# Sample state updates between a chunk's halves, and v norm passes behind the score copies, in a two-layer hybrid decoder step

## The edit

The matmuls of the state update and of the squares' sums move on TensorE from the end of a chunk to the place between the halves of the next one. VectorE's state update moves to just behind the first low part of that next chunk. ScalarE's squares wait for the sample outputs to be added (a new semaphore) and no longer for the state update. The closing passes of the v norm move on VectorE from `i` = 7 to `i` = 8, where they stand behind that chunk's copies of the scores.

```diff
+    NORMED_AT = LN_AT + 2
...
                 split_high(c + AHEAD, 0)
                 if SAMPLE_AT < i <= SAMPLE_AT + H:
                     hd = i - SAMPLE_AT - 1
-                    act.wait_ge(s0_ready, H * L + hd + 1)
+                    act.wait_ge(oadd_ready, H * L + hd + 1)
                     if hd >= 2:
                         act.wait_ge(ostat_psum, H * L + hd - 1)
                     fn(sq[:, hd % 2, :], Q[:, hd], ACT.Square).then_inc(osq_ready, 1)
...
                 split_low(c + AHEAD, 0)
+                if SAMPLE_AT < i <= SAMPLE_AT + H:
+                    hd = i - SAMPLE_AT - 1
+                    dve.wait_ge(su_psum, H * L + hd + 1)
+                    st = s0[hd]
+                    for b in range(NSEQ):
+                        ins = v.scalar_tensor_tensor(out=st[:, b], in0=st[:, b], scalar=el[:, hd, NPC + b:NPC + b + 1],
+                                                     in1=bank[4 + b // 4][:, 128 * (b % 4):128 * (b % 4) + 128],
+                                                     op0=ALU.mult, op1=ALU.add)
+                    ins.then_inc(s0_ready, 1)
...
-                if i == LN_AT + 1:
+                if i == NORMED_AT:
                     dve.wait_ge(layer_in, 64 * (L + 1))
...
                     dve.wait_ge(so_psum, H * L + hd + 1)
                     dve.wait_ge(o_ready, H * L + hd + 1)
-                    link(v.tensor_tensor(Q[:, hd, TP:T], Q[:, hd, TP:T], bank[6][:, 0:64], ALU.add))
-                    dve.wait_ge(su_psum, H * L + hd + 1)
-                    st = s0[hd]
-                    for b in range(NSEQ):
-                        ...
-                    ins.then_inc(s0_ready, 1)
+                    v.tensor_tensor(Q[:, hd, TP:T], Q[:, hd, TP:T], bank[6][:, 0:64], ALU.add).then_inc(oadd_ready, 1)
...
+            def sample_update(hd, L=L):
+                cs = slice(128 * hd, 128 * hd + 128)
+                pe.wait_ge(vex_ready, H * L + hd + 1)
+                if hd:
+                    pe.wait_ge(s0_ready, H * L + hd)
+                for n in range(0, HS, 2):
+                    for b in (0, 1):
+                        bs = slice(HROWS * b, HROWS * b + HROWS)
+                        ins = mm(bank[4 + b][:, 128 * n:128 * n + 256], kdt[bs, PAIRS, cs], vex[bs, n:n + 2, :],
+                                 start=True, stop=True)
+                ins.then_inc(su_psum, 1)
+                pe.wait_ge(osq_ready, H * L + hd + 1)
+                for t, (s0_, _) in enumerate(STAT):
+                    n = NT * hd + t
+                    ins = mm(bank[7][:, n:n + 1], sq[:, hd % 2, s0_:s0_ + 128], ones[:, 0:1], start=True, stop=True)
+                ins.then_inc(ostat_psum, 1)
...
+                meanwhile = None
+                if SAMPLE_AT < i <= SAMPLE_AT + H:
+                    def meanwhile(hd=i - SAMPLE_AT - 1):
+                        sample_update(hd)
+                elif i == B_AT:
+                    meanwhile = spread_out
...
                     products(L, sec, c, (2 * part, 2 * part + 1), True, True, xh, xl,
-                             between=spread_out if i == B_AT else None)
+                             between=meanwhile)
...
                     if hd:
-                        pe.wait_ge(s0_ready, H * L + hd)
+                        pe.wait_ge(oadd_ready, H * L + hd)
...
-                    pe.wait_ge(vex_ready, H * L + hd + 1)
-                    for n in range(0, HS, 2):
-                        ...
-                    ins.then_inc(su_psum, 1)
-                if SAMPLE_AT < i <= SAMPLE_AT + H:
-                    hd = i - SAMPLE_AT - 1
-                    pe.wait_ge(osq_ready, H * L + hd + 1)
-                    for t, (s0_, _) in enumerate(STAT):
-                        ...
-                    ins.then_inc(ostat_psum, 1)
```

More of the change, by code:

```diff
@@ L440, in hybrid_trunk_program @@
     shift_done = sem("slots_ready_or_shifted")
+    oadd_ready = sem("sample_output_added")
     MB = mark_after[-1]
@@ L1362, in _ @@
                     dve.wait_ge(o_ready, H * L + hd + 1)
-                    link(v.tensor_tensor(Q[:, hd, TP:T], Q[:, hd, TP:T], bank[6][:, 0:64], ALU.add))
-                    dve.wait_ge(su_psum, H * L + hd + 1)
-                    st = s0[hd]
-                    for b in range(NSEQ):
-                        ins = v.scalar_tensor_tensor(out=st[:, b], in0=st[:, b], scalar=el[:, hd, NPC + b:NPC + b + 1],
-                                                     in1=bank[4 + b // 4][:, 128 * (b % 4):128 * (b % 4) + 128],
-                                                     op0=ALU.mult, op1=ALU.add)
-                    ins.then_inc(s0_ready, 1)
+                    v.tensor_tensor(Q[:, hd, TP:T], Q[:, hd, TP:T], bank[6][:, 0:64], ALU.add).then_inc(oadd_ready, 1)
                 if i == ONORM_AT:
@@ L1899, in _ @@
                     ins.then_inc(so_psum, 1)
-                    pe.wait_ge(vex_ready, H * L + hd + 1)
-                    for n in range(0, HS, 2):
[L1902 to L1905, removed]
-                    ins.then_inc(su_psum, 1)
-                if SAMPLE_AT < i <= SAMPLE_AT + H:
-                    hd = i - SAMPLE_AT - 1
-                    pe.wait_ge(osq_ready, H * L + hd + 1)
-                    for t, (s0_, _) in enumerate(STAT):
-                        n = NT * hd + t
-                        ins = mm(bank[7][:, n:n + 1], sq[:, hd % 2, s0_:s0_ + 128], ones[:, 0:1], start=True, stop=True)
-                    ins.then_inc(ostat_psum, 1)
             if L % 2 == 0:
```

## What the kernel has to compute

```python
def layer_norm(x, g, b):
    xf = x.astype(jnp.float32)
    mu = jnp.mean(xf, axis=-1, keepdims=True)
    xc = xf - mu
    y = xc * lax.rsqrt(jnp.mean(xc * xc, axis=-1, keepdims=True) + EPS)
    return (y * g.astype(jnp.float32) + b.astype(jnp.float32)).astype(x.dtype)

def hgrn2_recurrence(q, logf, k, v, s0):
    ...
    def step(S, inp):
        qc, gc, kc, vc = inp
        G = jnp.cumsum(gc, axis=1)
        o_inter = jnp.einsum('bthd,bhdv->bthv', qc * jnp.exp(G), S)
        decay = jnp.exp(jnp.where(causal, G[:, :, None] - G[:, None, :], -jnp.inf))
        scores = jnp.einsum('bthd,bshd,btshd->bhts', qc, kc, decay)
        o_intra = jnp.einsum('bhts,bshv->bthv', scores, vc)
        G_last = G[:, -1]
        k_dec = kc * jnp.exp(G_last[:, None] - G)
        S = jnp.exp(G_last)[..., None] * S + jnp.einsum('bshd,bshv->bhdv', k_dec, vc)
        return S, o_inter + o_intra
    ...

def token_mixer(xn, s0, lb, w_in, ln_v_g, ln_v_b, ...):
    z = xn @ w_in
    u, v, q, fz, iz, gz, gate_a, gate_b = jnp.split(z, cuts, axis=-1)
    v = layer_norm(jax.nn.gelu(v, approximate=False), ln_v_g, ln_v_b)
    a = chunk_spatial_gate(u, v, w_spatial, b_spatial)
    ...
    o, s_new = hgrn2_recurrence(qf, logf, kf, iz, s0)
    o = o * lax.rsqrt(jnp.mean(o * o, axis=-1, keepdims=True) + EPS)
    o = o * hgrn_norm_g
    b = o * jax.nn.silu(gz)
    merged = jax.nn.sigmoid(gate_a) * (a @ w_branch_a) + jax.nn.sigmoid(gate_b) * (b @ w_branch_b)
    return merged @ w_out, s_new, v
```

## Where the time went without the edit

| what | value |
|---|---|
| time, median of 3 runs | 1589.17 us (1588.21 to 1591.74) |
| profiled execution, its own time | 1580.36 us |
| span of the profile | 1578.7 us |
| TensorE (PE) busy | 1548.8 us (98%) |
| TensorE weight load (PEld) busy | 1385.2 us (88%) |
| VectorE (DVE) busy | 1184.1 us (75%) |
| ScalarE (ACT) busy | 1014.4 us (64%) |
| GpSimd (POOL) busy | 91.7 us (6%) |
| mean granted clock of TensorE | 0.989 |

### Profiler output for the unedited kernel

How to read it: one execution, slowest core, us unless ns; L and a number is a source line. 1 busy time by engine, 2 the same in 40 slices (tenths; PEclk the granted TensorE clock), 3 DMA queues, 4 the chain that set the end, 5 groups by cost and what they waited for, 6 DMA issues and landing times.

```text
span 1578.7 us, 25620 instructions
## 1 busy us (share of the span) xinstructions
PE 1548.8 (98%) x8916; PEld 1385.2 (88%) x8917; DVE 1184.1 (75%) x1529; ACT 1014.4 (64%) x1211; POOL 91.7 (6%) x111
## 2 busy tenths in 40 slices
PE   9999999999999999999999999999999999999996
PEld 8889999999999989999988888888888888888784
DVE  6577448744445688636679899898989989899796
ACT  6763335543433775234487888878888888888784
POOL 4000110000000000110000010010101001010000
PEclk9999999999999999999999999999999999999998
DMA  7434554455445433454489999999999999999994
GB/s 236 133 124 135 154 160 133 140 155 147 141 147 154 134 120 124 129 158 135 154 293 370 370 380 374 375 375 371 381 368 376 377 373 377 370 382 375 362 358 181
DMA packets 223103, 398.58 MB, mean 252 GB/s; under 512 B 12368, under 2 KB 103552, under 8 KB 223024
## 3 DMA queue, kind: packets, MB, share of 16 engines
q1 hardware_dynamic: 215920, 372.84, 67.9%
q0 software_dynamic: 6752, 24.02, 5.3%
q10 hardware_dynamic: 352, 0.66, 0.1%
HBM read 383.84 MB, written 13.63 MB: 252 GB/s over the span
## 4 chain that ended last, share of the span: by engine, by line
PE 68%; DVE 11%; DMA 9%; issue 6%; ACT 5%; DVEq 0%; ACTq 0%; POOL 0%; SPq 0%; POOLq 0%
PE bank L1636 11%; PE bank L1638 10%; PE bank L1637 10%; PE bank L2015 6%; PE bank L2017 6%; PE bank L2016 6%; DVE weights_low L1504 5%; DMA weights_raw<-in_moe_w_down 4%; DMA weights_raw<-in_moe_w_up 3%; PE bank L2004 3%; PE bank L2006 3%; PE bank L2005 3%; ACT weights_high L982 2%; PE bank L1851 2%; DMA weights_raw<-in_moe_w_gate 2%
## 5 line engine op out<-in xcount | busy, mean ns | idle before, releaser
L1504 DVE TENSOR_TENSOR weights_low<-weights_raw,weights_high 128x1024 fp32r<-128x1024 f32 x522 | 620.1, 1221 | 75.4 <-ACT weights_high L982 64.7
L982 ACT ACTIVATE weights_high<-weights_raw 128x1024 fp32r<-128x1024 f32 x522 | 548.6, 1059 | 137.2 <-DMA weights_raw<-in_moe_w_up 45.8
L1068 DVE TENSOR_TENSOR weights_low<-weights_raw,weights_high 128x1024 fp32r<-128x1024 f32 (+1 forms) x186 | 224.4, 1212 | 249.4 <-ACT weights_high L732 249.0
L732 ACT ACTIVATE weights_high<-weights_raw 128x1024 fp32r<-128x1024 f32 (+1 forms) x186 | 193.3, 1045 | 208.7 <-PE bank L1638 200.3
L2015 PE MATMUL bank<-weights_high,expert_in_high 128*128 128x512 f32 (+1 forms) x768 | 290.1, 378 | 3.3 <-DVE weights_low L1504 2.7
L1636 PE MATMUL bank<-moving_high,weights_high 128*128 128x320 f32 x912 | 287.0, 315 | 0.7 <-DVE moving_low L1159 0.7
L2017 PE MATMUL bank<-weights_high,expert_in_low 128*128 128x512 f32 (+1 forms) x768 | 286.7, 373 | 0.0
L2016 PE MATMUL bank<-weights_low,expert_in_high 128*128 128x512 f32 (+1 forms) x768 | 286.0, 372 | 0.0
L1638 PE MATMUL bank<-moving_high,weights_low 128*128 128x320 f32 x912 | 283.4, 311 | 0.0
L1637 PE MATMUL bank<-moving_low,weights_high 128*128 128x320 f32 x912 | 283.4, 311 | 0.0
L1636 PEld LDWEIGHTS bank<-moving_high,weights_high 128*128 128x128 f32 x912 | 172.9, 190 | 3.2 <-DVE moving_low L1159 1.6
(11 more groups left out here) (355 smaller groups left out, 1875.1 us busy)
## 6 DMA issues: line engine op xcount, KB each, us to landing
weights_raw<-in_moe_w_gate SPq DMA_DIRECT2D x176, 512.0 KB, 5.5
weights_raw<-in_moe_w_up SPq DMA_DIRECT2D x176, 512.0 KB, 5.7
weights_raw<-in_moe_w_down SPq DMA_DIRECT2D x176, 512.0 KB, 5.4
weights_raw<-in_w_in SPq DMA_DIRECT2D x80, 512.0 KB, 3.6
weights_raw<-in_dense_w_gate SPq DMA_DIRECT2D x22, 512.0 KB, 3.8
weights_raw<-in_dense_w_up SPq DMA_DIRECT2D x22, 512.0 KB, 3.8
weights_raw<-in_w_out SPq DMA_DIRECT2D x16, 512.0 KB, 3.4
weights_raw<-in_dense_w_down SPq DMA_DIRECT2D x16, 512.0 KB, 3.4
```

Source lines behind the costliest of these rows:

```text
L982: fn(whi[:, p % RING, 0:n], raw[:, p % RING, 0:n], ACT.Copy).then_inc(high_done, 1)
L1068: v.tensor_tensor(wlo[:, p % RING, 0:n], raw[:, p % RING, 0:n], whi[:, p % RING, 0:n].bitcast(F), ALU.subtract).then_inc(low_done, 1)
L1504: v.tensor_tensor(wlo[:, p % RING, 0:n], raw[:, p % RING, 0:n], whi[:, p % RING, 0:n].bitcast(F), ALU.subtract).then_inc(low_done, 1)
```

## A guess before measuring

The prediction took TensorE to bound both touched stages, so only its waits, clock dips and extra matmul time count. Gains of -6.0 us and costs of +6.0 us nearly cancel: 1588.5 us, range 1584 to 1593.

## Measured

About level: a run takes 0.47% more time than it did.

| what | before | after |
|---|---|---|
| median of 8 runs each | 1588.69 us | 1591.8 us |
| range of the runs | 1582.58 to 1591.74 us | 1588.37 to 1595.53 us |
| ratio after to before, 95% interval | | 1.0047 (1.0027 to 1.0066) |
| span of the profile | 1578.7 us | 1586.7 us |
| TensorE busy | 1548.8 us | 1549.7 us |

The kernel became slower, by 0.47% (about 7.5 us: 0.0047 of 1588.69). The medians lie only 3.1 us apart and the means of the eight runs 4.4 us; single runs of one kernel spread over some 7 to 9 us, so the ratio with its interval is the measure here, and a size in microseconds taken from it is uncertain by some 3 us either way. Of the 8.0 us by which the two profiles differ, TensorE's busy time takes 0.9 us only: the rest is idle time.

The account below looks back on a forecast made before the run.

Parts of the forecast that it names:

- The added cost: Sample stage: TensorE waits about 0.65 us for squares, eight times, +5.2 us; stream breaks +0.8 us; sum +6.0 us.
- lost clock counted as a gain: Sample stage: cutting the run of small matmuls in two wins back about half the lost clock, -1.7 us.
- the less likely case: Sample stage: new waits draw dips of about 1.5 us in two or three chunks, old ones stay: 1594 us; slower 0.26.
- the v norm passes behind the score copies: Score stage: with the passes set behind the copies, TensorE's two waits for score copies leave the path, -2.8 us.
- The lost clock in the score stage: Second layer's score stage: clock of 0.96 over 45 us behind the longer wait, about 1.8 us, 1.5 us counted as gone.

## Afterwards

### Why the prediction was wrong: the new waits came as priced, the gains set against them did not

The change moved state updates and squares' sums between the halves of TensorE's next chunk and the v norm passes behind the next score copies. It was forecast to cancel itself (1588.5 us beside 1589.17 us); it made the kernel 0.47% slower (0.27% to 0.66%), about 7.5 us.

**The main cause.** The sums that now stand between the halves need squares that ScalarE takes only behind its weights pass, and that pass waits for TensorE's first half. TensorE idles 0.50 us for each of eight heads, 4.0 us in all. With the two ScalarE statements exchanged, so that the squares stand ahead of the weights pass, and all else of the change kept, the waits went, and the ratio to the kernel before fell from 1.0047 to 1.000 (0.9981 to 1.0018). That exchange won lost clock too: the sample stages had no dip (a stretch of about 3 us at half clock) in 16 heads of two profiles, where the changed stage had 6 in 16. With the v norm in its old place, where nothing but the exchange differs, the ratio fell from 1.0052 to 0.9987, about 10 us: 4.0 us of waits, 0.6 us of broken stream, and an estimated 5 us of clock, as the timed runs' mean granted clock over the span rose from 0.9883 to 0.9915 (before: 0.9897 and 0.9901 beside them).

**The added cost was nearly right.** The prediction read from ScalarE's timeline that TensorE would wait 0.65 us per head and lose 0.1 us more by a second break of the stream, 6.0 us for eight heads. Heads at full clock went from 10.66 to 11.32 us, 0.66 us each or 5.3 us: 0.50 us of wait and 0.16 us of broken stream. The break without the wait was 0.08 us a head (10.74 us with squares first).

**The first step that failed: lost clock counted as a gain.** The prediction took about half of the sample stage's lost clock as won, -1.7 us, because the change cuts the run of small matmuls in two. Nothing was won. The changed kernel's profile shows two more dips, about +3.1 us; the prediction had priced new dips only as the less likely case. That the change itself adds dips is not shown: two profiles of the old sample stage have 2 and 3 dips in eight heads, two of the changed one 4 and 2, and the timed runs' clocks (0.9891 in the changed kernel, 0.9883 with the sample stage changed alone, 0.9897 before) make it an estimated 1 to 2 us of lost clock, hardly clear of their scatter. Two shorter runs of small matmuls with an idle gap in one of them were no better than the longer run without a gap; without the gap no dip was left. In the changed kernel one of the four dips starts with the first matmul behind the sums, the other three 0.7 to 1.0 us later. The Trainium skill, "TensorE: Matmul & The Clock Gate", section "What's actually happening", says that the clock has two levels, 2.4 GHz and half of it, and that the engine's recent activity decides between them. The lower level agrees with this trace: in a dip 320 columns in 0.267 us are 1.2 GHz. Each dip of the sample stages stands behind idle time or small matmuls.

**The second step that failed, and by the profile the larger one: the v norm passes behind the score copies.** The prediction removed TensorE's waits for the score copies, -2.8 us, since the passes take 4.6 us on VectorE (from the first start to the last end; from first to last start, as the prediction has it, they take 3.9 us) and the longest wait is 1.9 us. The waits grew by 2.5 us, to 5.3 us: 5.3 us off the forecast, where the lost clock was 4.8 us off. VectorE's timeline in the changed kernel, first layer:

```profile
96.60 1.23 DVE L1070 TENSOR_TENSOR weights_low<-weights_raw,weights_high 128x1024 fp32r<-128x1024 f32 x1 [2.07 <-ACT weights_high L734]
99.62 1.23 DVE L1070 TENSOR_TENSOR weights_low<-weights_raw,weights_high 128x1024 fp32r<-128x1024 f32 x1 [1.80 <-ACT weights_high L734]
...
109.11 2.34 DVE L1070 TENSOR_TENSOR weights_low<-weights_raw,weights_high 128x1024 fp32r<-128x1024 f32 x2
...
114.16 1.34 DVE L1318 COPY_PREDICATED scores<-level_masks,bank 128x512 f32<-128x512 int32 x2
```

And in the kernel before:

```profile
100.32 2.35 DVE L1068 TENSOR_TENSOR weights_low<-weights_raw,weights_high 128x1024 fp32r<-128x1024 f32 x2
...
107.27 1.23 DVE L1068 TENSOR_TENSOR weights_low<-weights_raw,weights_high 128x1024 fp32r<-128x1024 f32 x1 [0.81 <-ACT weights_high L732]
110.30 1.23 DVE L1068 TENSOR_TENSOR weights_low<-weights_raw,weights_high 128x1024 fp32r<-128x1024 f32 x1 [1.80 <-ACT weights_high L732]
...
114.24 1.36 DVE L1307 COPY_PREDICATED scores<-level_masks,bank 128x512 f32<-128x512 int32 x2
```

In the old place the passes filled time in which VectorE would have waited for ScalarE's high parts: the low parts of the next chunk follow without a gap. In the new place VectorE idles 2.07 and 1.80 us for those high parts, 3.87 us over the two chunks instead of 0.81 and 1.80, 2.61 us, and the passes then push back the following chunk's copies. The 1.26 us more of idle time matches the 1.2 us by which the first layer's score stage grew. So one wait of TensorE became two in each layer: 0.95 us before, 0.43 and 1.79 us after, in the first. What the prediction missed is that the copies could not come 4.6 us earlier, as ScalarE's weights pass stood ahead of them, and that the passes, set behind one chunk's copies, stand ahead of the next one's.

**The lost clock in the score stage.** Counted at -1.5 us, and it went: the second layer's stage showed 0.96 over 45 us before and 1.00 after. It paid for about half of the 2.5 us more of waits. It is not a sure gain: with squares first and the passes in the old place the stretch from 598.60 to 607.81 us, behind the same long wait, ran at 1.00. So this term came as forecast by these two profiles, and need not by others.

**What stays open.** With the v norm moved alone the kernel took 1.003 times the time before (1.0013 to 1.0047), 4.7 us by the ratio and 3.3 us by the medians, while its trace accounts for 1 to 2.5 us in the score stage and 1.5 us for one more sample dip; with squares first, the passes in the new place came out at 1.000 and in the old at 0.9987, about 2 us apart. That it costs is shown by the single move's interval; how much is not settled. Nor do the parts add up: the v norm alone (4.7 us) and the sample stage alone (1.0052, 8.2 us) make 12.9 us, while the two together cost 7.5 us; with intervals of about 3 us either way on each this may be scatter. With squares first the time comes out even, by its trace, because something is won and something lost: the dips that the kernel before had are gone, against the break of the stream and the v norm's new place. Nor was it tried why the clock falls behind some heads and not behind others.

### What to carry to other kernels

Work set between two halves of a busy engine's stream is only free if its inputs are ready there: look up what stands ahead of the producer in its own program, and what that waits for. Here the producer's input was ready 2.6 us before its engine went on, and exchanging two statements won back the whole loss, to within 0.2%. Before moving passes off a wait, look whether they fill idle time where they are, and which wait stands one step further on. And count dips of the clock in more than one profile before a gain or a loss is put down to them: the same code showed two and three, and four and two.

### What the runs showed of the hardware

- TensorE's granted clock fell to half for about 3 us (0.87 over a head of 12.86 us, which costs about 1.5 us) behind a wait of 0.50 us between 1.13 and 0.83 us of small matmuls, in four of eight heads of one profile and two of eight of another. With no wait it fell in two and three of eight behind 2.9 to 3.7 us of small matmuls in a row (the sample stage of the kernel before), and in two of eight behind 2.5 us (only the state update between the halves). With the same small matmuls between the halves and no wait, in runs of 1.9 us at most, it fell in none of 16 heads.
- ScalarE took its work strictly in the order of its program: it stood idle for 3.98 us in front of a weights pass whose turn had not come, with the squares' input ready behind it for 2.6 us. The Trainium skill, "TensorE: Matmul & The Clock Gate", section "Architectural detail: the array is 16× 32×32, not 1× 128×128", calls its queue strict FIFO; the trace agrees, with those 3.98 us.
- The part from the last head's sample outputs to the end, mostly the experts, took 869.9 to 880.3 us in seven profiles of kernels in which it is the same but for the last head's update and sums, with 2.7 to 7.6 us of waits for low weights. Differences of that size in a whole span say nothing about a change elsewhere.
